# Depthwise convolution as nine matmuls per 32 channels over four token phases, the norm beside the merge, and expert results scattered by index

**Trace summary.** How to read it: one execution, slowest core, us unless ns; L and a number is a source line. 1 busy time by engine, 2 the same in 40 slices (tenths; PEclk the granted TensorE clock), 3 DMA queues, 4 the chain that set the end, 5 groups by cost and what they waited for, 6 DMA issues and landing times.

```text
span 3182.9 us, 36206 instructions; the slowest of 8 cores (3140.4 to 3182.9 us)
## 1 busy us (share of the span) xinstructions
PE 2133.1 (67%) x10055; PEld 973.4 (31%) x10055; DVE 1323.3 (42%) x2456; ACT 849.5 (27%) x1751; POOL 652.5 (20%) x948
## 2 busy tenths in 40 slices
PE   3668588777787854988761199967752687778600
PEld 1323233333333321433320044424431343333200
DVE  4984355555555552210101512216664232222266
ACT  2442234433343332221212411103320121111132
POOL 2550113333333332202000001000001122212121
PEclk8889798899988875999885599987765898888855
DMA  7328887878777786799985027332214978778864
GB/s 153 107 80 146 145 94 83 109 99 111 99 98 101 94 102 90 66 110 113 110 102 68 0 80 116 83 75 90 99 64 148 273 237 248 243 251 268 269 222 176
DMA packets 260637, 415.68 MB, mean 131 GB/s; under 512 B 90087, under 2 KB 201339, under 8 KB 254428
## 3 DMA queue, kind: packets, MB, share of 16 engines
q0 software_dynamic: 212288, 291.30, 55.2%
q1 hardware_dynamic: 48158, 122.08, 11.6%
HBM read 586.86 MB, written 169.37 MB: 238 GB/s over the span
## 4 chain that ended last, share of the span: by engine, by line
PE 41%; issue 16%; DMA 14%; DVE 12%; ACT 7%; POOLq 5%; POOL 4%; DVEq 1%; ACTq 0%; SPq 0%
DMA sb_we<-we_s,sb_widx 10%; PE pp_ps L743 5%; PE pp_ps L1625 5%; POOLq L91 4%; PE pp_ps L1022 4%; PE pp_ps L1188 4%; PE pp_ps L1182 3%; PE pp_ps L755 3%; PE pp_ps L1260 2%; PE pp_ps L1637 2%; PE pp_ps L1275 2%; PE pp_ps L1190 2%; PE pp_ps L465 2%; ACT sb_tt L1310 1%; DVE sb_xt L349 1%
## 5 line engine op out<-in xcount | busy, mean ns | idle before, releaser
L1625 PE MATMUL pp_ps<-sb_we,sb_xt 128*128 128x512 bf16 x1008 | 285.4, 447 | 140.8 <-DMA sb_we<-we_s,sb_widx 140.8
L743 PE MATMUL pp_ps<-sb_wvg,sb_u_own 128*128 128x512 bf16 x1024 | 298.6, 445 | 36.1 <-DMA sb_wq<-w_in 35.8
L1037 PE MATMUL pp_ps<-sb_zext,sb_dg 128*128 128x512 bf16 x992 | 229.2, 395 | 42.9 <-ACT sb_dg L1059 42.9
L1706 DVE TENSOR_TENSOR sb_hb<-sb_sgm,pp_ps 128x512 bf16<-128x512 f32 x63 | 43.3, 687 | 385.7 <-PE pp_ps L1625 359.1
L1625 PEld LDWEIGHTS pp_ps<-sb_we,sb_xt 128*128 128x128 bf16 x1008 | 108.9, 111 | 293.4 <-issue 222.9
L743 PEld LDWEIGHTS pp_ps<-sb_wvg,sb_u_own 128*128 128x128 bf16 x1024 | 109.1, 110 | 174.9 <-issue 100.0
L1037 PEld LDWEIGHTS pp_ps<-sb_zext,sb_dg 128*128 128x128 bf16 x992 | 98.9, 100 | 172.8 <-issue 64.3
L1570 POOL DMA_INDIRECT sb_we<-we_s,sb_widx x63 | 63.2, 1004 | 420.2 <-PE pp_ps L1637 412.9
L638 POOL TENSOR_SCALAR sb_rv<-sb_mv 128x1 f32<-128x1 f32 x128 | 28.6, 224 | 496.7 <-DVE sb_mv L937 496.5
L1670 ACT ACTIVATE sb_sgm<-pp_ps 128x512 f32<-128x512 f32 x63 | 37.6, 597 | 342.4 <-PE pp_ps L1625 342.4
L1637 PE MATMUL pp_ps<-sb_we,sb_hT 128*128 128x512 bf16 x504 | 119.1, 379 | 1.2 <-DVE sb_hT L1712 1.2
(11 more groups left out here) (340 smaller groups left out, 4220.8 us busy)
## 6 DMA issues: line engine op xcount, KB each, us to landing
we_s<-w_exp_gate POOLq DMA_DIRECT2D x32, 1024.0 KB, 20.4
we_s<-w_exp_up POOLq DMA_DIRECT2D x32, 1024.0 KB, 31.6
we_s<-w_exp_down POOLq DMA_DIRECT2D x32, 1024.0 KB, 37.9
y_s<-sb_y SPq DMA_DIRECT2D x63, 512.0 KB, 10.4
sb_rb<-retT_s SPq DMA_DIRECT2D x8, 2048.0 KB, 10.3
sb_xt<-xa SPq DMA_DIRECT2D x18, 512.0 KB, 5.1
sb_xt<-xo SPq DMA_DIRECT2D x16, 512.0 KB, 3.9
sb_wae<-w_ada POOLq DMA_DIRECT2D x8, 1024.0 KB, 17.6
```

Source lines behind the costliest of these rows:

```text
L743: pe.matmul(pv[:], lhsT=K.u_own[:, k, c * 128:(c + 1) * 128], rhs=W["wvg"][:, k, :], start=(k == 0), stop=False)
L1037: ins = pe.matmul(pc[:], lhsT=K.DG[ct % 2][:, t, :], rhs=K.zext[:, ct, o0:o0 + 512], start=(t == 0), stop=(t == 30))
L1625: ins = pe.matmul(K.PS[j][:], lhsT=X[:, k * 128:(k + 1) * 128], rhs=W[:, j * 4096 + k * 512:j * 4096 + (k + 1) * 512], start=(k == 0), sto ...
```

**Timings so far.**

| | us |
|---|---|
| median of 3 runs (lowest, highest) | 3191.83 (3190.18, 3223.45) |
| the profiled execution | 3184.82 |
| its span on the slowest core | 3182.9 |
| spans of the 8 cores | 3140.4 to 3182.9 |
| mean granted TensorE clock of the cores | 0.820 to 0.825 of full |

**Computes.**

```python
u = h * (1 + scale) + shift                       # adaLN, one scale and shift per channel
q, k, v, g, glu, gates = split(u @ w_in + b_in)
o = retention_bidir(rope(q), rope(k), v)          # other tokens and context give the start states
za, zb = split(glu)
z = za * sigmoid(zb)
z = depthwise_conv(z, w=31 taps, pad 15) + b      # 1024 channels
z = silu(layernorm(z) * g + b)
y_a = (silu(g) * headnorm(o)) @ w_ret_out;  y_b = z @ w_conv_out + b
mix = (sig(ga) * y_a + sig(gb) * y_b) @ w_mix_out + b
h1 = layernorm(ALPHA * h + gt_m * mix)
# MoE: best of 4 groups, then the top 2 of its 8 experts, with weights w1, w2
h2 = layernorm(ALPHA * h1 + gt_f * (w1 * E1(t) + w2 * E2(t)))   # E(t) = (silu(t Wg) * (t Wu)) Wd
```

**Change tried.** Four things change.

1. Stage A: POOL does nothing. An own tile is transposed as it was loaded, in float32 (8 transposes into `PS[4]` and `PS[5]`), and ACT modulates it channel by channel on the way out, in 8 operations. Sixteen small transposes at the start put scale and shift onto partitions (`modc`). `xt` of an own tile is free when it has been transposed.
2. Stage B: the GLU projection has tokens on PSUM's partitions. For four channel groups of 256, four blocks and four phases p (tokens 4n + p), 8 matmuls take every fourth column of `u_own` as the stationary operand and both GLU halves (512 columns) as the moving one; a ninth adds the bias. DVE's product goes into `ZT`, PE transposes it so that a partition is 32 p + channel of a group of 32, ACT copies it to `Z`. The halo is projected as before and put in by 32 small copies. The convolution has for each of 32 groups 9 matmuls (shifts of four tokens), each with a 128 by 128 matrix that DVE makes from a host-laid tap table in one operation of 1152 elements; ACT and DVE copy the four phases to `z2` at a step of 4.
3. Stage C: one stage. Blocks 0 and 1 are normed at its start, block 2 before round 3 and block 3 before round 7 of the merge; Ln and Exp replace root and reciprocal. 5 instead of 12 experts are converted in stage B, 4 at the start of stage C and 3 after its last weights. One fence is gone.
4. Stage E: the route also makes `yidx`, each slot's place in the order (token tile, choice, token), with places out of bounds for empty slots. POOL scatters a result by it, with the waits shown below; SP reads the tail's rows with plain loads. `sidx` is gone.

The diff, cut to its core:

```diff
 def p1_sp(K, S, sp):
-        sp.wait_ge(S("v_u" if kind == "aux" else "g_u"), i + 1)
+        sp.wait_ge(S("v_u" if kind == "aux" else "p_xo"), i + 1)
-def p1_pool(K, S, pool):
-        pool.tensor_tensor(x, x, K.rows[0:rows, 0, D:2 * D], ALU.mult).then_inc(S("g_m"), 1)
-        pool.tensor_tensor(K.ub[i % 2][0:rows, :], x, K.rows[0:rows, 0, 0:D], ALU.add).then_inc(S("g_u"), 1)
 def p1_pe(K, S, pe):
+            if i >= 1:
+                pe.wait_ge(S("a_xo"), i)
+            for k in range(8):
+                ins = pe.transpose(K.PS[4 + k // 4][:, (k % 4) * 128:(k % 4) * 128 + rows],
+                                   K.xt[n % 3][0:rows, k * 128:(k + 1) * 128], K.ident[0:rows, 0:rows])
 def p1_act(K, S, act):
+                    ins = act.activation(K.u_own[:, k, i * 128:(i + 1) * 128], src, AF.Identity, bias=K.modc[:, k:k + 1],
+                                         scale=K.modc[:, 8 + k:9 + k])
 def p3a_pool(K, S, pool):
+    for j in range(2):
+        c0 = GLU_OFF + j * 1024
+        pool.dma_start(out=K.bz[:].rearrange("a (c j n) -> a c j n", j=2, n=256)[:, :, j, :],
+                       in_=K.b_in[:, c0:c0 + 1024].rearrange("a (c n) -> a c n", n=256)).then_inc(S("d_bz"), 16)
     p3c_weights(K, S, pool, 2)
     p3c_weights(K, S, pool, 3)
+    for cg in range(2, 4):
+        pool.wait_ge(S("p_zh"), cg - 1)
+        p3a_weights(K, S, pool, cg)
     for ex in range(EX_P2, EX_P2 + 3):
         conv_experts(K, S, pool, ex)
-    pool.wait_ge(S("p_za"), 40)
+    pool.wait_ge(S("p_zh"), 4)
     p3c_weights(K, S, pool, 0)
     p3c_weights(K, S, pool, 1)
-    for ex in range(EX_P2 + 3, NE):
+    for ex in range(EX_P2 + 3, EX_P2 + 5):
         conv_experts(K, S, pool, ex)
 def p3a_pe(K, S, pe):
+    pe.wait_ge(S("d_bz"), 32)
+                for k in range(8):
+                    pe.matmul(pz[:], lhsT=K.u_own[:, k, nb * 512:(nb + 1) * 512].rearrange("p (n f) -> p n f", f=4)[:, :, p],
+                              rhs=wz[:, k, :], start=(k == 0), stop=False)
+    pe.wait_ge(S("a_zt"), 16)
+    pe.wait_ge(S("v_zs"), 32)
+    for g in range(NG):
+        for x in range(9):
+            ins = pe.matmul(pc[:], lhsT=K.DG[:, g % DGR, x * 128:(x + 1) * 128], rhs=K.Z[:, g, x:x + ZN], start=(x == 0), stop=(x == 8))
+P3B_AT = {0: (0, 1), 3: (2,), 7: (3,)}
 def p3c_pool(K, S, pool):
+    for ex in range(EX_P2 + 5, EX_P2 + 9):
+        conv_experts(K, S, pool, ex)
     for jj in range(4):
         pool.wait_ge(S("p_y"), 13 + jj)
         p3c_weights(K, S, pool, 4 + jj)
+    for ex in range(EX_P2 + 9, NE):
+        conv_experts(K, S, pool, ex)
 def p3c_act(K, S, act):
+        if it in (3, 7):
+            sblk =P3B_AT[it][0]
+            p3b_square(K, S, act, sblk)
+            p3b_stat_act(K, S, act, sblk)
+            p3b_silu(K, S, act, sblk)
         act.wait_ge(S("p_g"), it + 1)
+def p4_scatter(K, S, pool, i, ylast):
+    tl = p4_tile(i)
+    pool.wait_ge(S("v_y"), 2 * (i + 1))
+    pool.indirect_dma_start(out=K.y_d, out_offset=bass.IndirectOffsetOnAxis(ap=K.yidx[:, tl:tl + 1], axis=0),
+                            in_=K.Y[i % 3][:], in_offset=None, bounds_check=ylast, oob_is_err=False
+                            ).then_inc(S("d_y%d" % (i % 3)), 16)
 def p4_pool(K, S, pool):
...
+        if i >= NSTR:
+            p4_scatter(K, S, pool, i - NSTR, ylast)
 def p4_sp(K, S, sp):
-    for i in range(NS):
-        tl = p4_tile(i)
-        sp.wait_ge(S("v_y"), 2 * (i + 1))
-        sp.dma_start(out=K.y_d[tl * 128:(tl + 1) * 128, :], in_=K.Y[i % 3][:]).then_inc(S("d_y%d" % (i % 3)), 16)
+            for c in range(2):
+                r0 = (2 * tile + c) * 128
+                sp.dma_start(out=K.YG[tile % 3][c][:], in_=K.y_d[r0:r0 + 128, :]).then_inc(S("d_yg%d" % (tile % 3)), 16)
```

More of the change, by code:

```diff
@@ L2033, in build_program @@
         pU.close()
-        fence(9)
+        fence(8)
+        K.PSB = [es.enter_context(nc.psum_tensor("pp_pse%d" % i, [128, 1024], BF16)) for i in range(2)]
         with contextlib.ExitStack() as p4:
@@ L2118, in prep_inputs @@
     vecs[R_L1B:R_L1B + 8] = f(inp["ln1_b"])[0].reshape(8, 128)
+    cw = f(inp["conv_dw"])[0]
+    cwp = np.zeros((4, 32, 37 * NG), np.float32)
+    for p in range(4):
+        for sh in range(9):
+            for q in range(4):
+                t = 4 * (sh - 4) + p - q + 15
+                if 0 <= t < 31:
+                    for g in range(NG):
+                        cwp[p, :, 36 * g + 4 * sh + q] = cw[t, 32 * g:32 * g + 32]
+        cwp[p, :, 36 * NG:] = f(inp["conv_dw_b"])[0].reshape(NG, 32).T
     shared = {
+        "cwp": cwp.reshape(128, 37 * NG),
         "cstb": cstb, "vecs": vecs,
```

522 lines of the change are left out of this document (291 added, 231 removed).

**Forecast.** No one engine bounds the kernel everywhere, so it summed by stage: -55 - 207 - 57 + 3 - 36 - 4 = -356 us, from 3184.8 to 2829, with the median 7 above: 2836 us, range 2770 to 2940.

**Outcome.** New time over old: 0.9126, so faster.

| | us |
|---|---|
| kernel before, median of 4 runs (lowest, highest) | 3199.49 (3190.18, 3223.45) |
| changed kernel, median of 4 runs (lowest, highest) | 2929.45 (2919.40, 2957.55) |
| ratio, with its 95% interval | 0.9126 (0.9065 to 0.9188) |
| forecast, range | 2836 (2770 to 2940) |
| profiled execution after; its span, and of the 8 cores | 2919.4; 2918.3, 2866.9 to 2918.3 |

A forecast was written before the change was run, and what follows sets the result against it.

The forecast's parts named there:

- -55 for -55: Stage A, keys and own tiles: without POOL's two operations per own tile, 136 us against 191, a gain of 55 us.
- The spare of 0.45 us over ACT: Stage A, per own tile: DVE at 6.8 us stays the bound, ACT at 6.35 us just under it.
- ACT makes three copies at a pitch of 0.58 us ... Three engines lie within 10%, PE last: Stage B, convolution: per group ACT's copies take 1.74 us, DVE 1.9, PE 1.94; convolution 62 us of PE.
- The drain sets the end: Stage B: POOL's drain, awaiting queued weight conversions, ends the stage at 252 us, not PE's 208; gain 207 us.
- The prediction's own rival, that the step of four costs 60 us: Stage B, projection: stationary loads of every fourth column cost up to 60 us more; kernel 2896 us, chance 0.06.
- It just fits ... at nothing I cost it only because the fence comes that late.: Stage C: 331 us of DMA work fit into 343 us, so transfers were taken to cost nothing.
- The rival on DMA: Stage C: retention loads and conversions share worse, second-half weights or fence come late; 40 to 60 us, 2886, chance 0.14.
- the norm's waits: Stage C, merge: PE waits for ACT's norm work on blocks 2 and 3, about 16 us each, 32 us.
- its term: Stage E, experts: scattering valid rows alone, 16.8 MB in place of 33.0, gains 36 us, between 0 and 63.
- the scatter's rival: Stage E: PE waits 2 us more behind each weight load for scatter and token gather, 64 us; 2936 us, chance 0.13.
- the ring of three: Stage E: DVE waits for result buffers until scatters land; kernel slower than before from some 43 us of landing, chance 0.02.

The follow-up runs named there:

- e_contig: Changed kernel with the convolution's copies writing z2 contiguously and the merge reading it at a step of 512 elements; ratio to the kernel before 0.9424.

**Why the prediction was right and where it was not.**

**Stage A, right: -55 for -55.** The cause was DVE drawn out by POOL: its busy time fell by 56 us with the same operations, and POOL's work put back beside it cost 25 and 40 us. The pitch of a tile is 6.72 us for 6.8. The spare of 0.45 us over ACT sufficed: ACT is busy 112 of 136 us, DVE 113.

**Stage B, the step that failed: "ACT makes three copies at a pitch of 0.58 us ... Three engines lie within 10%, PE last", and with it "The drain sets the end".** The pitch came from rows with 128 partitions and a contiguous result. I did write down that no row shows results written at a step, but priced the unknown (0 to 60 us) by stationary loads alone, where it is indeed nothing, and not by the 128 copies, where it is 0.7 us each. ACT's 96 copies alone are 133 us, so a convolution forecast at 62 us of PE took 140. The prediction's own rival, that the step of four costs 60 us, stood for the loads; that its size is near the 52 us of this stage is luck. The drain as worked out was right (e_contig brings it out, 254 us by the median of the cores for 252); it was covered. The same sum with 1.39 us has the convolution at 133 us and the stage at 139 + 7 + 133 = 279; of the 25 us more that came, 18 are the projection (164 for 146, 15 of them units of 2.17 us for 1.94, by the bias matmul) and 7 what lies before the first copy and after the last.

**Stage C, the step that failed: "It just fits ... at nothing I cost it only because the fence comes that late."** The rival on DMA had this with a chance of 0.14 and 40 to 60 us; what came is 25 us of waits in the second half and 7 of half clock behind them, in all 32 of the 48. It was not the sum: DMA is at 0.32 in the stage's last 70 us. Four sets of weights, which can only be issued as the ring of four comes free, two retention loads of 2 MB and three conversions fall into one stretch of 100 us. A sum over a stage can't see that. Taking the conversions out about halved these waits; what of the rest is the weights and what the retention loads no run took apart. Of the other 16 us, 7 are the first round (it ends at 40 us, 33 forecast), 5 the half clock behind the norm's waits, and 4 are open. Those waits themselves were right: 32 us for 32.

**Stage E, right in its term.** 37 to 42 us by the medians of the eight cores for 36, 15.3 MB for 16.2. The -11 of the table by stage comes in the main from comparing one core before with another after. Neither the scatter's rival (PE waits for token gathers only twice, 14.5 us, before once, 12.9) nor the ring of three came to pass. Mixing and routing cost 3 less than forecast. From the last expert product the tail takes 164 us for 168, the 4 that were forecast; the cut by stage puts them into E.

The two misses point the same way and sum to 100 us, the others to -10. Two rivals priced alone, at 2886 and 2896, were each near the size of one miss, and both misses came; no chance had been given to two at once. The range held because it reached to a third rival, the scatter's, that did not come. That the time lies in it is luck.
